# Bias tables from one expanded row each, and reciprocals spread ahead of the V products, in two attention stages

### What is the reference?

```
def fox_attention(h, w_in, b_f, q_gain, k_gain, w_o):
    ...
    log_f = jax.nn.log_sigmoid((f_logit + b_f).astype(jnp.float32))
    cum_f = jnp.cumsum(log_f, axis=1).transpose(0, 2, 1)
    ...
    for blk in range(s_ // FOX_BLOCK):
        q0 = blk * FOX_BLOCK
        kv_end = q0 + FOX_BLOCK
        s = jnp.einsum('bhqd,bhkd->bhqk', q[:, :, q0:kv_end], k[:, :, :kv_end]).astype(jnp.float32)
        s = s + cum_f[:, :, q0:kv_end, None] - cum_f[:, :, None, :kv_end]
        mask = (q0 + q_idx)[:, None] >= jnp.arange(kv_end)[None, :]
        p = jax.nn.softmax(jnp.where(mask, s, -jnp.inf), axis=-1)
        outs.append(jnp.einsum('bhqk,bhkd->bhqd', p.astype(v.dtype), v[:, :, :kv_end]))
    ...
```

### Which lines change?

The internal array in memory that held one row of 512 negated sums per head holds 1280 elements per head, the four prefixes one behind the other. Four writes instead of one fill it. Each head's table is then read by one load of 128 x 1280 elements instead of four of 128 x 128 to 128 x 512; the semaphore counts follow.

For plain pairs TensorE makes the spread reciprocals before the V products and signals them by themselves; the wait for VectorE's part of the transposed data moves behind them. ScalarE copies the spread reciprocals (before: the V products) out of the accumulator memory, and does so between the first four and the last two of six exponentials (before: behind all six). VectorE multiplies that copy with the V products (before: the copied V products with the spread reciprocals).

```diff
-        negcum = nc.dram_tensor("negcum", (HEADS, S), F32, kind="Internal").ap()
+        negcum = nc.dram_tensor("negcum", (HEADS, SEG[4]), F32, kind="Internal").ap()
...
-                        pl.dma_start(negcum, HT[0:HEADS, 0, :]).then_inc(cum_out, 16)
-                        pl.wait_ge(cum_out, 16)
+                        for qt in range(4):
+                            pl.dma_start(negcum[:, SEG[qt]:SEG[qt + 1]], HT[0:HEADS, 0, 0:128 * (qt + 1)]).then_inc(cum_out, 16)
+                        pl.wait_ge(cum_out, 64)
...
-                                for qt in range(4):
-                                    w = 128 * (qt + 1)
-                                    pl.dma_start(TB[slot][:, SEG[qt]:SEG[qt + 1]],
-                                                 negcum[h:h + 1, 0:w].broadcast_to((128, w))).then_inc(bias_in[slot], 16)
+                                pl.dma_start(TB[slot], negcum[h:h + 1, :].broadcast_to((128, SEG[4]))).then_inc(bias_in[slot], 16)
...
-                            pair_exp(p0 + i, i, (0, 1))
+                            pair_exp(p0 + i, i, (0,))
                         if 2 <= i <= PAIRS + 1 and plain(fox, i - 2):
-                            act.wait_ge(pv_done, p0 + i - 1)
-                            F(OT_flat(p0 + i - 2), attend_bank(6, g), ACT.Copy).then_inc(o_copied, 1)
+                            act.wait_ge(rz_spread, before(p0 + i - 1, 1, 0))
+                            F(OT_flat(p0 + i - 2), attend_bank(7, g), ACT.Copy).then_inc(rz_copied, 1)
+                        if 1 <= i < PAIRS:
+                            pair_exp(p0 + i, i, (1,))
...
-                                dve.wait_ge(o_copied, before(b + 1, 1, 0))
-                                TT(o, o, attend_bank(7, g), ALU.mult).then_inc(pv_read, 1)
+                                dve.wait_ge(rz_copied, before(b + 1, 1, 0))
+                                TT(o, attend_bank(6, g), o, ALU.mult).then_inc(pv_read, 1)
...
                 pe.wait_ge(pt_act, before(pair + 1, 2, 2))
-                pe.wait_ge(pt_vec, before(pair + 1, 3, 1))
-                bank, slot = attend_bank(6, g), 2 * (pair % 2)
                 if plain(fox, i):
-                    for kt in range(4):
-                        for u in range(2):
...
                     pe.wait_ge(rz_ready, pair + 1)
                     for qt in range(4):
                         for u in range(2):
                             mm = MM(attend_bank(7, g)[64 * u:64 * u + 64, 128 * qt:128 * qt + 128],
                                     rz[:, slot + u, qt:qt + 1].broadcast_to((128, 64)), ident[:, :],
                                     start=True, stop=True, skip_group_check=True)
+                    mm.then_inc(rz_spread, 1)
+                pe.wait_ge(pt_vec, before(pair + 1, 3, 1))
+                if plain(fox, i):
+                    for kt in range(4):
+                        for u in range(2):
...
```

More of the change, by code:

```diff
@@ L277, in build @@
             "pv_done", "pv_read", "sub_normed", "o_turned", "o_hi", "o_ready"))
-        bias_masked, rz_ready, combined, sub_summed, o_copied = (sem(n) for n in (
-            "bias_masked", "rz_ready", "combined", "sub_summed", "o_copied"))
+        bias_masked, rz_ready, combined, sub_summed, rz_spread, rz_copied = (sem(n) for n in (
+            "bias_masked", "rz_ready", "combined", "sub_summed", "rz_spread", "rz_copied"))
         lam_dot, lam_exp, sp_neg, sp_exp = (sem(n) for n in (
@@ L385, in _ @@
                             slot = 2 * (pair % 2) + u
-                            pl.wait_ge(bias_in[slot], 64 * (i // 2 + 1))
+                            pl.wait_ge(bias_in[slot], 16 * (i // 2 + 1))
                             for qt in range(4):
@@ L873, in pair_scores @@
                         elif rnd == 0:
-                            dve.wait_ge(bias_in[slot], 64 * 4 + 16 * (i // 2 + 1))
+                            dve.wait_ge(bias_in[slot], 16 * (4 + i // 2 + 1))
                         dve.wait_ge(score_done, 6 * pair + 2 * rnd + u + 1)
@@ L1336, in value_mms @@
             def value_mms(pair, i, fox, g):
+                bank, slot = attend_bank(6, g), 2 * (pair % 2)
                 pe.wait_ge(pt_act, before(pair + 1, 2, 2))
-                pe.wait_ge(pt_vec, before(pair + 1, 3, 1))
-                bank, slot = attend_bank(6, g), 2 * (pair % 2)
                 if plain(fox, i):
-                    for kt in range(4):
-                        for u in range(2):
[L1344 to L1347, removed]
                     pe.wait_ge(rz_ready, pair + 1)
@@ L1353, in value_mms @@
                                     start=True, stop=True, skip_group_check=True)
+                    mm.then_inc(rz_spread, 1)
[3 more added lines that the diff above has]
+                        for u in range(2):
+                            at_, n = 10 * u + KT_AT[kt], 4 - kt
+                            mm = MM(bank[64 * u:64 * u + 64, 128 * kt:512], VB[:, kt, 128 * i + 64 * u:128 * i + 64 * u + 64],
+                               PTS[:, at_:at_ + n, :].rearrange("p n q -> p (n q)"), start=(kt == 0), stop=(kt == 3),
+                               skip_group_check=True)
                 else:
```

### Where does the old version spend its time?

How to read it: one execution, slowest core, us unless ns; L and a number is a source line. 1 busy time by engine, 2 the same in 40 slices (tenths; PEclk the granted TensorE clock), 3 DMA queues, 4 the chain that set the end, 5 groups by cost and what they waited for, 6 DMA issues and landing times. The chain is left out here.

```text
span 3139.6 us, 35899 instructions
## 1 busy us (share of the span) xinstructions
PE 3014.9 (96%) x13700; PEld 2439.8 (78%) x13700; DVE 1625.8 (52%) x2177; ACT 1112.7 (35%) x1476; POOL 167.8 (5%) x294
## 2 busy tenths in 40 slices
PE   6999989999999999978999999979999998999999
PEld 4888868888788887755788877657888877788887
DVE  7645566544653336654533345675544647655453
ACT  3322233222332223343432323363433436444232
POOL 0100001000010001042000000000000003000000
PEclk8999989999999999988999999989999999999999
DMA  7645516544362322263222222322232222222222
GB/s 278 224 157 181 180 41 221 187 155 149 126 200 94 100 94 85 81 124 78 84 97 97 97 94 68 127 85 78 90 101 100 87 94 82 79 97 97 95 94 74
DMA packets 101408, 366.76 MB, mean 117 GB/s; under 512 B 11808, under 2 KB 12192, under 8 KB 101296
## 3 DMA queue, kind: packets, MB, share of 16 engines
q1 hardware_dynamic: 76944, 277.08, 26.5%
q0 software_dynamic: 24352, 88.13, 9.5%
HBM read 363.03 MB, written 2.13 MB: 116 GB/s over the span
## 5 line engine op out<-in xcount | busy, mean ns | idle before, releaser
L724 DVE TENSOR_TENSOR wl<-raw,wh 128x1024 fp32r<-128x1024 f32 x501 | 612.2, 1230 | 1054.1 <-ACT wh L415 1052.5
L1247 PE MATMUL PS<-HH,wh 128*128 128x512 f32 x2488 | 980.5, 394 | 17.1 <-DVE HL L954 6.5
L1247 PE MATMUL PS<-HH,wl 128*128 128x512 f32 x2488 | 969.5, 390 | 0.0
L1247 PE MATMUL PS<-HL,wh 128*128 128x512 f32 x2488 | 969.3, 390 | 0.0
L415 ACT ACTIVATE wh<-raw 128x1024 fp32r<-128x1024 f32 x501 | 523.5, 1055 | 1235.3 <-PE PS L1247 1177.8
L1247 PEld LDWEIGHTS PS<-HH,wh 128*128 128x128 f32 x2488 | 467.9, 188 | 122.3 <-issue 12.5
L1247 PEld LDWEIGHTS PS<-HL,wh 128*128 128x128 f32 x2488 | 468.0, 188 | 102.1 <-issue 5.8
L1247 PEld LDWEIGHTS PS<-HH,wl 128*128 128x128 f32 x2488 | 467.9, 188 | 98.0
L1247 PE MATMUL PS<-AH,wh 128*128 128x512 f32 x848 | 330.6, 390 | 5.2 <-DVEq L1173 3.2
L1247 PE MATMUL PS<-AH,wl 128*128 128x512 f32 x848 | 330.6, 390 | 0.0
L1247 PE MATMUL PS<-AL,wh 128*128 128x512 f32 x848 | 330.5, 390 | 0.0
(11 more groups left out here) (233 smaller groups left out, 2797.5 us busy)
## 6 DMA issues: line engine op xcount, KB each, us to landing
raw<-in_stream SPq DMA_DIRECT2D x501, 512.0 KB, 3.3
acc<-in_stream POOLq DMA_DIRECT2D x86, 512.0 KB, 4.7
piece<-in_stream POOLq DMA_DIRECT2D x42, 512.0 KB, 4.7
arena<-in_stream SPq DMA_DIRECT2D x16, 512.0 KB, 11.9
TBa<-in_alibi POOLq DMA_DIRECT2D x8, 640.0 KB, 4.8
TBb<-in_alibi POOLq DMA_DIRECT2D x4, 640.0 KB, 4.3
piece<-in_alibi POOLq DMA_DIRECT2D x4, 640.0 KB, 5.5
arena<-in_x SPq DMA_DIRECT2D x1, 2048.0 KB, 10.8
```

The source lines that it names most:

```text
L724: TT(wl[:, r, :], raw[:, r, :], wh[:, r, :].bitcast(F32), ALU.subtract).then_inc(lo_done, 1)
L1247: mm = MM(PS[g % 2][:, j, :], l, x, start=(first and i == 0), stop=(last and i == 2))
```

### How long did it take before?

| what | value |
|---|---|
| median of 3 runs | 3137.52 us |
| the profiled execution | 3141.48 us |
| span of its profile | 3139.6 us |
| mean granted TensorE clock | 0.983 |
| TensorE busy | 3014.9 us (96%) |
| VectorE busy | 1625.8 us (52%) |
| ScalarE busy | 1112.7 us (35%) |
| GpSimd busy | 167.8 us (5%) |
| TensorE busy, first attention, 1398.0 to 1412.3 us | 11.11 us of 14.30, granted clock 0.76 |
| TensorE busy, second attention, 2050.5 to 2059.6 us | 8.29 us of 9.10, granted clock 1.00 |

### Faster or slower?

New time over old: 0.9875, so faster.

The changed kernel took 3099.91 us, the median of 4 runs (3097.76 to 3100.42), against 3137.98 us for the kernel before, the median of 4 (3136.32 to 3141.91): 38 us less, a ratio of 0.9875 with a 95% interval of 0.986 to 0.9889. The profiled execution took 3100.42 us.

What follows compares the result with a forecast made beforehand. GpSimd's table loop was taken to bound the first attention, the other engines' period the second. Gains of 28.5, 1 and 3 us, together 32.5 off 3137.5, gave 3105 us, range 3097 to 3118.

Steps and rivals of the forecast that it cites:

- The main cause: First attention: GpSimd's 14.4 us table loop sets the pace; two loads per pair free it, five periods giving 28.5 us.
- The loop's length: GpSimd's loop in the first attention: 0.5 + 4.8 + 2 x 1.7, about 8.7 us instead of 14.4.
- The feared way to a slower time: First attention's loads: 128 readers of one 5 KB row slow each other; loop 16 us, 3143 us; chance of slower 0.02.
- The period's gain: Plain pair's 9.1 us period: copy after four exponentials removes TensorE's wait for VectorE's multiply, at most 0.8 us won.
- the sum's missing end: First attention: the sum counted periods of pairs 3 to 7 and the first two pairs, with no term for the end.
- 1 us for the first two pairs: First attention: gain of 1 us for its first two pairs, beside the five periods' 28.5 us.
- four plain pairs at 0.8 us: Second attention: four plain pairs each win 0.8 us from the moved copy, 3 us in all.

### Why was the prediction right, and what its sum left out?

The forecast was 3105 us, with 3097 to 3118 as the range; the kernel took 3099.91 us, against 3137.98 us before.

- **The main cause held.** The forecast said that GpSimd's loop of 14.4 us per pair, which loads and masks the bias tables, set the pace of the first attention, and that whole tables in one load each would free it. It did: VectorE's waits for the tables, up to 4.05 us each before the change, are gone, and this is the main cause of the 38 us. From pair 2's first score to pair 7's that attention fell from 72.4 to 41.5 us, 31.0 us against 28.5 forecast. With the changed loads alone the kernel took 3106.5 us against 3139.3 us before, 33 of the 38 us; with the changed order alone 3132.7 us.
- **The loop's length held**: 8.7 us forecast, 8.0 us measured. The forecast took a whole table's 4.8 us to landing from the second attention, whose rows are all different; a single row read for 128 partitions took 5.1 us. The feared way to a slower time, readers of one row holding each other up, did not show: 346 GB/s while busy against 166 before. The forecast said that the loop would no longer set the pace, yet its sum went by the loop's 8.7 us, as it put the other engines at 8.3. Measured, the pace is 8.07 us, in which TensorE is busy throughout, and the loop is only just below it, at 7.8 to 8.0 us: so a period much shorter than this would have met the loop (not run).
- **Why the loads got faster** was left open. Both count: with whole rows but still eight loads per pair, each to 32 partitions, the loop was about 10.2 us, so whole rows gave some 4.2 us of it, and fewer loads over more partitions each 2.2 us. Which of the two, the number of loads or their partitions, those 2.2 us belong to was not parted.
- **The period's gain was sized too small.** The forecast allowed 0.8 us per pair, as TensorE's idle 0.81 us was all that could be won; the period fell from 9.10 to 8.07 us, 1.03 us. TensorE's work in a period took 8.07 us and not the forecast 8.3: the twenty transposes took 2.40 us in one run, against 1.09 and 1.53 us in two. What moved it was right: with the copy put back behind all six exponentials the period was 9.1 us again.
- **The step that failed is the sum's missing end.** It counted the periods up to the last pair and 1 us for the first two pairs, and nothing for the stretch from the last pair's first score to the projection. That stretch lost 9.6 us (25.4 to 15.9), while the first two pairs gained nothing (6.35 to 6.53 us between their first scores). It was to be seen in the trace of before:

```profile
1449.85 4.48 PE L1345 MATMUL PS<-PTS,arena 128*64 128x512 f32 x16 [0.87 <-DVE PTS L1120]
1454.14 1.06 PE L1351 MATMUL PS<-ident,rz 128*64 128x128 f32 x16
```

- With no more scores to fill the time, TensorE waits for VectorE's transposed data, then makes V products, then the spread reciprocals, and copy and multiply follow one by one. The V products of the last pair but one took 4.48 us, at the lower of the clock's two levels (1.2 and 2.4 GHz; the granted clock was 0.50 from 1449.85 to 1454.1 us), after TensorE had stood for 3.33, 1.31 and 0.87 us; those of the last pair, at the higher, took 2.37 us. VectorE's multiply waited for the last two pairs as follows, before, and then after:

```profile
1455.94 0.69 DVE L1102 TENSOR_TENSOR acc<-acc,PS 128x512 f32<-128x512 f32 x1 [4.85 <-ACT acc L594]
...
1463.07 0.69 DVE L1102 TENSOR_TENSOR acc<-acc,PS 128x512 f32<-128x512 f32 x1 [3.42 <-ACT acc L594]
```
```profile
1417.28 0.69 DVE L1102 TENSOR_TENSOR acc<-PS,acc 128x512 f32<-128x512 f32 x1 [1.01 <-PE PS L1353]
...
1423.11 0.69 DVE L1102 TENSOR_TENSOR acc<-PS,acc 128x512 f32<-128x512 f32 x1 [2.10 <-PE PS L1353]
```

- After the change the reciprocals are spread while TensorE would wait for that data. Timeline of TensorE, after:

```profile
1413.99 1.09 PE L1344 MATMUL PS<-ident,rz 128*64 128x128 f32 x16 [0.25 <-ACT PTS L604]
1414.91 2.32 PE L1353 MATMUL PS<-PTS,arena 128*64 128x512 f32 x16
1417.16 2.40 PE L1378 MATMUL PS<-ident,acc 128*128 128x128 f32 x20
```

- Each part has a share in it: the stretch took 19.7 us with the loads alone and 19.8 us with the order alone; the two gains, 5.8 and 5.7 us, overlap, as both together give 9.6. Of the loads' share 2.8 us is the last pair's second table, which had come that much late, and the rest, about 3 us, lies in TensorE's waits and in matmuls at the lower clock, which were not parted: with the loads alone the V products that had taken 4.48 us took 2.37 us. With the whole change but the copy behind all six exponentials the stretch took 16.9 us, so with the tables in time the order is worth 2.8 us and the copy's place 1.0. All of these are read from one trace of each kernel.
- **The second attention: the number fitted, the count did not.** The forecast had four plain pairs at 0.8 us; two periods became 1.03 us shorter, 2.1 us, and another 1.7 us came from elsewhere. With the loads alone that attention was 2.5 us shorter as well, with no part of its own work changed. The difference lies in its last four pairs, where a run of twelve score matmuls took, before and then after:

```profile
2088.57 3.79 PE L1331 MATMUL PS<-arena 64*128 64x128 f32 x12
```
```profile
2045.81 2.00 PE L1331 MATMUL PS<-arena 64*128 64x128 f32 x12
```

- The engine was at the lower clock in the first (granted 0.50) and at the higher in the second, after waits of 2.91 and 1.59 us for VectorE just before. The traces speak against counting this share as the change's: with the loads alone, where this attention has the same instructions as before, these matmuls took 2.00 us as well, and with the tables in four loads of 32 partitions, where it has those of the changed kernel, they took 2.62 us. With the order alone, which is what the change does to this attention, it became 2.2 us shorter, about the two periods' 2.1. What decides when the clock falls there is open.
- **Where the two errors met:** the missing 9.6 us and the undersized gain of the pace (2.5 us) are more than what the medians show beyond the forecast (5 us), since 3.2 us of the 44.2 won in the attentions were lost outside them, and the profiled execution of before lay 3.5 us above its median. The traces' 44.2 us taken off 3137.98 us would be 3094 us, below the range. That the time fell inside it is so in part luck: nothing in the forecast stood for those two differences, and no run explains them.

### What carries over to other kernels?

When the engines of a skewed loop wait for small tables, add up the loader's own loop (issue, landing, its work on the data) and set it against the period that the same engines show in a stage with no such wait: the slower one is the pace, and the gain stops at the other (here 8.07 us, with the loader's loop at 7.8 to 8.0). Load a repeated pattern whole, from a source laid out as the tile is, in one transfer over all partitions: here that cut the issue of a pair's loads from 4.25 to 1.09 us and the wait for the first table from 4.13 to 3.61 us, with the second landed by then. When a stage's pace changes, price its end by itself, since what overlaps in the steady steps stands in a row behind the last one, and after waiting it may run at the lower clock.

### What did the runs show of the hardware?

- One 5 KB row in memory, read for 128 partitions, loads about as fast as a table of different rows: 5.1 against 4.8 us for 640 KB (4.4 to 5.4 against 4.3 to 5.5 us over the buffers), 346 GB/s while busy.
- The same 5.24 MB in four times as many loads, each of 32 partitions with whole rows, kept the queue busy for 22.3 instead of 15.1 us (235 against 346 GB/s); GpSimd's issue of eight took 3.90 us against 1.09 us for two.
- TensorE's granted clock from 1352 to 1462 us was 0.81 while it waited for tables (72% busy), and 0.97 with 95% busy. The page "TensorE: Matmul & The Clock Gate" of the Trainium skill, section "What's actually happening", has the lower rate as the default and activity as what lifts it; the rows agree in direction. So a wait taken away on TensorE can give back more than its own length: the V products of the last pair but one went from 4.48 to 2.32 us.
